# Down product of the wide expert passes turned round, with the result transposed back and scaled on VectorE

## The chip, the cores and the metric

The kernel runs on one core of one Trainium2 chip. The metric is device time in microseconds (us) of one execution, the median of several runs; lower is better. The engines named below are TensorE (PE; its weight loads are the row PEld), VectorE (DVE), ScalarE (ACT), GpSimd (POOL) and SyncE (SP), which work side by side and are ordered by semaphores.

## The reference

One encoder layer on 2048 tokens plus 16 meta tokens, width 1024: a combined projection, windowed attention and a convolution group side by side, an output projection with `w_out`, and then a mixture of experts. The change touches the load of `w_out` and, above all, the experts:

```python
logits = t @ router_w + router_b                   # t: 2048 normed rows of 1024
top_val, top_idx = lax.top_k(logits, 4)            # 4 of 32 experts for each row
gates = softmax(top_val)
xs = t[tok]                                        # rows sorted by expert, 8192 in all
gu = ragged_dot(xs, w_gate_up) + b_gate_up         # 1024 -> 2 x 1024 for each expert
gate, up = minimum(gu[:, :1024], 7), clip(gu[:, 1024:], -7, 7)
act = gate * sigmoid(1.702 * gate) * (up + 1)
y = (ragged_dot(act, w_down) + b_down) * gates     # 1024 -> 1024
out = segment_sum(y, tok)                          # added into the row of each token
```

## The kernel before

Five stages follow each other: `project`, `attend`, `route` (output projection, router, row lists), `plan` (a table of passes) and `experts`. The last takes the largest part of the time.

A **pass** is up to 384 rows of one expert. `plan` sorts the passes into classes by width (`WIDTHS`, 384 down to 192 in steps of 16, L60), widest first; each class has a loop of its own on PE, and the other engines have two loops, one for the wide passes (over 256 rows, `tiles` = 3 tiles of 128 rows, their instructions always 384 columns wide) and one for the narrow ones (2 tiles, 256 columns). With the given inputs there are 32 passes: 13 wide ones, of 384, 368, 352, 336 (two), 320 (two), 304 (two), 288 and 272 (three) rows, and 19 narrow ones.

Every product is made of three float32r matmuls: high by high, high by low part, low by high. So every weight is split first: ACT writes the high half (`high`, L1795) and DVE the difference (`low`, L1936), in halves of a chunk of 512 columns; six chunks make a pass (four of `w_gate_up`, two of `w_down`), and three chunk buffers go round. SP loads a raw half when `low` has freed its buffer (L1701). PE waits for the low half of a chunk with `low_ready` (L1883, L1921).

A pass runs so on PE (`body`, L1911):

- `gate_up` (L1878): 8 groups f of 48 matmuls, weights stationary, the pass's rows moving (as many columns as the pass has rows). Two groups share a chunk. After group f, DVE takes the two results out of PSUM (`take`, L1974 and L1977), ACT makes the sigmoid (L1836), POOL multiplies (L1757), DVE clamps and multiplies (L1984), ACT writes the high part of the activation (L1831) and DVE the low part (L1990). `take(f)` waits for the low part of f - 2.
- the rows of the next pass are turned in between (`turn`, L1864, four transposes each, six of them in a wide pass), and ACT and DVE split them (L1813, L1948).
- `down` (L1898): for each tile of rows and each half of the columns one group of 24 matmuls, the activations stationary and 512 columns of `w_down` moving. That is 6 groups in a wide pass, whatever its width, and 4 in a narrow one. The first group waits at each of its 8 steps for the low part of that activation (`al_ready`, L1904). ACT copies each result out of PSUM with the row's gate as scale (L1853) into `y_rows`.

POOL adds a finished tile of rows to the output with an accumulating indirect DMA (L1782) as soon as both of its halves are there; `landed` (L1773) waits until it has landed, and only then does POOL go on to the multiplications of the next pass. In its loop over the tiles, tile 2 is issued after tile 0 has landed.

In `route`, the eight row blocks of `w_out` are loaded with a semaphore each (`w_loaded`, L1009) and split at steps 1 to 5 of that pipeline (`W_STEPS`): ACT and DVE wait for the block that they take (L1223, L1440), POOL follows DVE (L1135).

## Time and profile before

| | |
|---|---|
| median of 3 runs | 3575.34 us (3574.42 to 3575.49) |
| the profiled execution, its own time | 3579.77 us |
| its span, first to last instruction | 3576.7 us |
| PE busy | 3454.9 us, 97% |
| DVE busy | 2291.2 us, 64% |
| ACT busy | 1571.2 us, 44% |
| POOL busy | 843.5 us, 24% |
| the 19 narrow passes and 13 wide passes | from 1089.3 us to the end of the span |

The span starts with the first instruction and ends with the last; the execution's own time has some 3 us more around it. A busy PE is not a PE at its peak, since matmuls overlap and their ends are modelled: what tells the rate is the distance of the starts. In a timeline row the first number is the start, the second the duration; what stands in square brackets is how long the engine was idle before and what ended that. `x4` means four like instructions merged in one row.

### The profile page before, as it was taken

What the parts mean: (1) busy time and instruction counts of PE and PEld (TensorE: products, weight loads), DVE (VectorE), ACT (ScalarE), POOL (GpSimd) and SP (SyncE); (2) the same over time, 40 slices, a digit from 0 to 9 for tenths busy, and PEclk for the clock granted to TensorE, in tenths of its full rate; (3) what the DMA queues carried; (4) which work ended last, traced back from release to release, by engine and by line L of the source; (5) the groups of instructions that cost most, each with busy time, mean ns of one, the idle gap of its engine ahead of it and who ended that gap; (6) DMA issues with size and microseconds to landing.
All of it is one profiled execution on the core that took longest, in us unless ns stands there. A gap on an engine that the chain in (4) does not pass through costs nothing.

```text
span 3576.7 us, 61949 instructions
## 1 busy us (share of the span) xinstructions
PE 3454.9 (97%) x22274; PEld 3074.9 (86%) x22274; DVE 2291.2 (64%) x3068; ACT 1571.2 (44%) x2240; POOL 843.5 (24%) x817
## 2 busy tenths in 40 slices
PE   8999989979948999999999999999999999999998
PEld 6777766668838999999999999999999999999997
DVE  2299988657755555555556666665666676676775
ACT  2222246656623334333444444444444454454454
POOL 0000033223422222222222233212222222322222
PEclk9999999979968999999999999999999999999999
DMA  3000000032224555555565666667667667667666
GB/s 114 24 18 24 1 25 0 1 101 95 101 77 162 165 157 165 160 159 176 171 181 177 182 193 192 198 209 213 207 204 231 213 215 236 216 214 237 214 216 194
DMA packets 385382, 539.80 MB, mean 151 GB/s; under 512 B 22386, under 2 KB 288627, under 8 KB 385236
## 3 DMA queue, kind: packets, MB, share of 16 engines
q1 hardware_dynamic: 356516, 454.56, 38.8%
q0 software_dynamic: 25712, 82.50, 10.1%
q10 hardware_dynamic: 3040, 1.14, 0.2%
q8 instruction: 82, 1.34, 0.2%
q14 instruction: 32, 0.26, 0.0%
HBM read 478.74 MB, written 59.38 MB: 150 GB/s over the span
## 4 chain that ended last, share of the span: by engine, by line
PE 69%; DMA 0%; issue 0%; DVE 0%; ACTq 0%; ACT 0%; POOLq 0%
PE experts_gu_ps L1893 15%; PE experts_gu_ps L1892 15%; PE experts_gu_ps L1894 15%; PE experts_dn_ps L1908 8%; PE experts_dn_ps L1906 8%; PE experts_dn_ps L1907 8%; PE experts_xt_ps L1871 2%; DMA experts_index<-slot_list 0%; DMA experts_xs<-hn_rows,experts_index 0%; DVE experts_wl L1940 0%; ACTq L1695 0%; DVE experts_xl L1948 0%; ACT experts_xh L1813 0%; POOLq L1608 0%; POOLq L1738 0%
## 5 line engine op out<-in xcount | busy, mean ns | idle before, releaser
L1892 PE MATMUL experts_gu_ps<-experts_xh,experts_wh 128*128 128x256 f32 (+12 forms) x4096 | 1185.7, 289 | 4.0 <-issue 2.4
L1893 PE MATMUL experts_gu_ps<-experts_xl,experts_wh 128*128 128x256 f32 (+12 forms) x4096 | 1186.2, 290 | 0.0
L1894 PE MATMUL experts_gu_ps<-experts_xh,experts_wl 128*128 128x256 f32 (+12 forms) x4096 | 1185.5, 289 | 0.2 <-issue 0.2
L1940 DVE TENSOR_TENSOR experts_wl<-experts_raw,experts_wh 128x2048 fp32r<-128x2048 f32 x388 | 1012.8, 2618 | 195.8 <-ACT experts_wh L1807 195.8
L1892 PEld LDWEIGHTS experts_gu_ps<-experts_xh,experts_wh 128*128 128x128 f32 x4096 | 779.7, 190 | 6.0 <-issue 4.8
L1893 PEld LDWEIGHTS experts_gu_ps<-experts_xl,experts_wh 128*128 128x128 f32 x4096 | 780.2, 190 | 1.2
L1894 PEld LDWEIGHTS experts_gu_ps<-experts_xh,experts_wl 128*128 128x128 f32 x4096 | 779.6, 190 | 0.5 <-issue 0.5
L1807 ACT ACTIVATE experts_wh<-experts_raw 128x2048 fp32r<-128x2048 f32 x388 | 740.4, 1908 | 12.6 <-DMA experts_raw<-in_w_gate_up 11.6
L1974 DVE TENSOR_SCALAR experts_g_act<-experts_gu_ps,bias_gu 128x256 f32<-128x256 f32 (+1 forms) x256 | 137.9, 538 | 632.6 <-PE experts_gu_ps L1894 632.6
L1836 ACT ACTIVATE experts_sg<-experts_g_act 128x256 f32<-128x256 f32 (+1 forms) x256 | 118.3, 462 | 858.9 <-DVE experts_g_act L1974 858.9
L1906 PE MATMUL experts_dn_ps<-experts_wh,experts_ah 128*128 128x512 f32 x1232 | 491.4, 399 | 0.0
L1908 PE MATMUL experts_dn_ps<-experts_wh,experts_al 128*128 128x512 f32 x1232 | 481.8, 391 | 0.0
L1907 PE MATMUL experts_dn_ps<-experts_wl,experts_ah 128*128 128x512 f32 x1232 | 480.1, 390 | 0.0
L1757 POOL TENSOR_TENSOR experts_sg<-experts_g_act,experts_sg 128x256 f32<-128x256 f32 (+1 forms) x256 | 245.5, 959 | 908.4 <-ACT experts_sg L1836 778.8
L198 DVE SCALAR_TENSOR_TENSOR conv<-hc,taps,conv (+2 forms) x480 | 337.1, 767 | 4.5 <-issue 0.2
L1782 POOL DMA_INDIRECT out<-experts_y_rows,experts_kept x77 | 122.2, 1586 | 818.1 <-ACT experts_y_rows L1853 799.3
L1853 ACT ACTIVATE experts_y_rows<-experts_dn_ps,experts_kept 128x512 f32<-128x512 f32 x154 | 106.0, 688 | 386.4 <-PE experts_dn_ps L1908 386.4
L1908 PEld LDWEIGHTS experts_dn_ps<-experts_wh,experts_al 128*128 128x128 f32 x1232 | 231.2, 188 | 50.1
L1907 PEld LDWEIGHTS experts_dn_ps<-experts_wl,experts_ah 128*128 128x128 f32 x1232 | 231.8, 188 | 45.5
L1906 PEld LDWEIGHTS experts_dn_ps<-experts_wh,experts_ah 128*128 128x128 f32 x1232 | 231.5, 188 | 44.4
L448 PE MATMUL project_u_ps<-project_xT,project_w_in 128*128 128x256 f32 (+1 forms) x1152 | 251.0, 374 | 0.0
L448 PEld LDWEIGHTS project_u_ps<-project_xT,project_w_in 128*128 128x128 f32 x1152 | 216.1, 200 | 31.6 <-issue 6.7
(250 smaller groups left out, 3780.7 us busy)
## 6 DMA issues: line engine op xcount, KB each, us to landing
experts_raw<-in_w_gate_up SPq DMA_DIRECT2D x520, 512.0 KB, 4.4
experts_raw<-in_w_down SPq DMA_DIRECT2D x256, 512.0 KB, 4.7
project_x_rows<-in_x SPq DMA_DIRECT2D x16, 512.0 KB, 3.6
route_x_t<-in_x SPq DMA_DIRECT2D x16, 512.0 KB, 4.1
hn_rows<-route_hn SPq DMA_DIRECT2D x16, 512.0 KB, 2.8
out<-route_h2b SPq DMA_DIRECT2D x16, 512.0 KB, 2.6
project_w_in<-in_w_in SPq DMA_DIRECT2D x8, 896.0 KB, 9.4
hn_rows<-attend_zeros SPq DMA_DIRECT2D x3, 512.0 KB
```

Source lines behind the costliest of these rows:

```text
L198: return k.nc.vector.scalar_tensor_tensor(out=k.conv[:, c, ds(first, width)], in0=k.hc[:, c, ds(first + (1 + t), width)], scalar=k.taps[:, ...
L448: return nc.tensor.matmul(u_ps[:, c, half, 0:cols], w_in[:, kk, first:first + P], xT[par][:, kk, 0:cols], start=kk == 0, stop=kk == KD - 1)
L1757: pool.tensor_tensor(sg[f % 2][:, 0:width], g_act[f % 2][:, 0:width], sg[f % 2][:, 0:width], ALU.mult).then_inc(gs_ready, 1)
L1807: nc.scalar.activation(wh[c % 3][:, part * 4:part * 4 + 4, :], raw[of][:, :, :], ACT.Copy) \
L1892: nc.tensor.matmul(o, h[:, kk, at], xh[:, kk, 0:width], start=kk == 0, stop=False)
L1893: nc.tensor.matmul(o, h[:, kk, at], xl[:, kk, 0:width], start=False, stop=False)
L1894: mm = nc.tensor.matmul(o, lo[:, kk, at], xh[:, kk, 0:width], start=False, stop=kk == KD - 1)
L1906: nc.tensor.matmul(o, ah[:, f, at], h[:, f, :], start=f == 0, stop=False)
L1907: nc.tensor.matmul(o, ah[:, f, at], lo[:, f, :], start=False, stop=False)
L1908: mm = nc.tensor.matmul(o, al[:, f, at], h[:, f, :], start=False, stop=f == F - 1)
L1940: nc.vector.tensor_tensor(wl[c % 3][:, ks, :], raw[(2 * c + part) % 3][:, :, :], wh[c % 3][:, ks, :].bitcast(F32), ALU.subtract) \
L1974: nc.vector.tensor_scalar(g_act[f % 2][:, 0:width], gu_ps[:, f % 2, 0, 0:width], bias_gu[:, f, ds(e, 1)], LIMIT, ALU.add, ALU.min) \
```

## The change

In wide passes the down product is made by blocks of 128 output columns: the weights are stationary and the pass's rows move (8 groups of 24 matmuls, each as wide as the pass). The result of a group is a transposed block, so ACT copies it to a buffer `yT` (two of them), PE turns it back with three transposes (`turn_y`) into the part of `gu_ps` that the gate and up products of odd f use, and DVE multiplies by the gates on the way into `y_rows` (`scale_y`). A new wait ahead of f = 1 of `gate_up` keeps these banks apart. All three tiles of `y_rows` are complete only after the eighth block, and POOL's three output DMAs wait for that. Splits of weights for the next pass move to blocks 0, 1, 4 and 5. Narrow passes keep their products; their counters get other steps. In `route` the blocks of `w_out` share a semaphore by step, so that a wait covers all blocks of its step.

```diff
--- before.py
+++ after.py
@@ -1006,7 +1006,12 @@
         lg_ps = ctx.enter_context(nc.psum_tensor("route_lg_ps", [P, 512], F32))
         mv_ps = ctx.enter_context(nc.psum_tensor("route_mv_ps", [P, 512], F32))
 
-        w_loaded = [sem(f"w_loaded{kk}") for kk in range(KD)]
+        W_STEPS = [[], [0], [1, 2], [3, 4], [5, 6], [7]]
+        w_loaded = {}
+        for step in W_STEPS[1:]:
+            w_loaded.update(dict.fromkeys(step, sem(f"w_loaded{step[0]}")))
+        w_parts = {kk: 16 * sum(N_KV if other < GROUP else 1 for step in W_STEPS if kk in step for other in step)
+                   for kk in range(KD)}
         w_high_ready = sem("w_high_ready")
         w_high_odd = sem("w_high_odd")
         w_low_even = sem("w_low_even")
...
@@ -1220,7 +1224,7 @@
                 def weight_high(t, par, m):
                     for kk in weights_at(t):
                         if kk % 2 == 0:
-                            act.wait_ge(w_loaded[kk], 32 if kk < GROUP else 16)
+                            act.wait_ge(w_loaded[kk], w_parts[kk])
                             nc.scalar.activation(w_high[:, kk, :], w_raw[kk][:, :], ACT.Copy).then_inc(w_high_ready, 1)
 
                 pipeline(act, TILES, [(9, copy_gates), (3, root_conv), (8, copy_turned), (6, split_high), (7, square),
...
@@ -1645,7 +1650,8 @@
         g_act = two("g_act", [P, PASS])
         u_act = two("u_act", [P, PASS])
         sg = two("sg", [P, PASS])
-        y_rows = [sb(f"y_rows{t}", [P, D]) for t in range(PT)]
+        y_rows = sb("y_rows", [P, PT, D])
+        yT = two("yT", [P, PASS])
         bias_gu = k.bias_gu
         gu_ps = ctx.enter_context(nc.psum_tensor("experts_gu_ps", [P, 2, 2, 512], F32))
         dn_ps = ctx.enter_context(nc.psum_tensor("experts_dn_ps", [P, 2, 512], F32))
...
@@ -1776,11 +1788,12 @@
                         pool.sem_inc(y_free, 1 if t + 1 < tiles else 1 + PT - tiles)
 
                     for t in range(tiles):
-                        pool.wait_ge(y_ready, p * FULL + (FULL + 2 if t + 1 == tiles else tiles + t + 3))
+                        pool.wait_ge(y_ready, p * DOWN + (DOWN + 2 if tiles == PT or t + 1 == tiles
+                                                          else tiles + t + 3))
                         pool.sem_inc(gather_begun, 1)
 
                         pool.indirect_dma_start(k.out[0], bass.IndirectOffsetOnAxis(ap=kept[:, t, 0:1], axis=0),
-                                                y_rows[t][:, :], None, compute_op=ALU.add).then_inc(y_stored[t], 16)
+                                                y_rows[:, t, :], None, compute_op=ALU.add).then_inc(y_stored[t], 16)
                         if t >= 1:
                             landed(t - 1)
                     landed(tiles - 1)
...
@@ -1843,15 +1857,28 @@
                     x_high(p + 1, 0, tiles)
                     x_high(p + 1, 1, tiles)
                     high(p, CHUNKS - 1, 1, tiles)
+                    if tiles == PT:
+                        for i in range(DOWN):
+                            act.wait_ge(dn_ready, p * DOWN + (i + 1))
+                            if i >= 2:
+                                act.wait_ge(y_turned, p * DOWN + (i - 1))
+                            nc.scalar.activation(yT[i % 2][:, 0:width], dn_ps[:, i % 2, 0:width], ACT.Copy) \
+                              .then_inc(yT_copied, 1)
+                            if i + 2 < FULL:
+                                x_high(p + 1, i + 2, tiles)
+                            if i % 4 < 2:
+                                high(p + 1, i // 4, i % 4, tiles)
+                        return
                     for q in range(2 * tiles):
-                        act.wait_ge(dn_ready, p * FULL + (q + 1))
+                        act.wait_ge(dn_ready, p * DOWN + (q + 1))
 
                         if q == 0:
                             act.wait_ge(y_free, p * PT + 1)
                             act.wait_ge(rows_kept, p + 1)
                         half, t = q // tiles, q % tiles
-                        nc.scalar.activation(y_rows[t][:, half * HALF:(half + 1) * HALF], dn_ps[:, q % 2, :], ACT.Copy,
-                                             scale=kept[:, t, 1:2].bitcast(F32)).then_inc(y_ready, step(q, tiles))
+                        nc.scalar.activation(y_rows[:, t, half * HALF:(half + 1) * HALF], dn_ps[:, q % 2, :], ACT.Copy,
+                                             scale=kept[:, t, 1:2].bitcast(F32)) \
+                          .then_inc(y_ready, down_step(q, tiles))
                         if q + 2 < 2 * tiles:
                             x_high(p + 1, q + 2, tiles)
                         if q < 2 * LEAD:
...
@@ -1885,6 +1912,8 @@
                             f = 2 * c + f2
 
                             pe.wait_ge(gu_taken, p * F + (f + 1))
+                            if f == 1:
+                                pe.wait_ge(y_ready, p * DOWN + 2)
                             for part in range(2):
                                 at = slice(part * 256 + f2 * P, part * 256 + (f2 + 1) * P)
                                 o = gu_ps[:, f2, part, 0:width]
...
@@ -1906,13 +1935,50 @@
                         nc.tensor.matmul(o, ah[:, f, at], h[:, f, :], start=f == 0, stop=False)
                         nc.tensor.matmul(o, ah[:, f, at], lo[:, f, :], start=False, stop=False)
                         mm = nc.tensor.matmul(o, al[:, f, at], h[:, f, :], start=False, stop=f == F - 1)
-                    mm.then_inc(dn_ready, step(q, tiles))
+                    mm.then_inc(dn_ready, down_step(q, tiles))
+
+                def down_columns(p, i, width):
+                    of, at = (4 + i // 4) % 3, slice(i % 4 * P, i % 4 * P + P)
+                    h, lo = wh[of], wl[of]
+                    o = dn_ps[:, i % 2, 0:width]
+                    if i % 4 == 0:
+                        pe.wait_ge(low_ready, p * (2 * CHUNKS) + (2 * (4 + i // 4) + 2 + 3))
+                    pe.wait_ge(yT_copied, p * DOWN + (i + 1))
+                    for f in range(F):
+                        if i == 0:
+                            pe.wait_ge(al_ready, p * F + (f + 3))
+                        nc.tensor.matmul(o, h[:, f, at], ah[:, f, 0:width], start=f == 0, stop=False)
+                        nc.tensor.matmul(o, h[:, f, at], al[:, f, 0:width], start=False, stop=False)
+                        mm = nc.tensor.matmul(o, lo[:, f, at], ah[:, f, 0:width], start=False, stop=f == F - 1)
+                    mm.then_inc(dn_ready, 1)
+
+                def turn_y(p, i, width):
+
+                    pe.wait_ge(yT_copied, p * DOWN + (i + 3))
+                    if i < 2:
+                        pe.wait_ge(gu_taken, p * F + (F + 2))
+                    else:
+                        pe.wait_ge(y_ready, p * DOWN + (i + 1))
+                    for t in range(PT):
+                        rows = min(P, width - t * P)
+                        mm = nc.tensor.transpose(gu_ps[0:rows, 1, i % 2, t * P:(t + 1) * P],
+                                                 yT[i % 2][:, t * P:t * P + rows], k.ident[:, :])
+                    mm.then_inc(y_turned, 1)
 
                 def body(p, width):
                     tiles = PT if width > 2 * P else 2
                     pe.wait_ge(xl_ready, p * FULL + (FULL + 2))
                     gate_up(p, width)
                     turn(p + 1, 0, tiles)
+                    if tiles == PT:
+                        for i in range(DOWN):
+                            if i + 1 < FULL:
+                                turn(p + 1, i + 1, tiles)
+                            down_columns(p, i, width)
+                            if i >= 1:
+                                turn_y(p, i - 1, width)
+                        turn_y(p, DOWN - 1, width)
+                        return
                     for q in range(2 * tiles):
                         half, t = q // tiles, q % tiles
                         if q + 1 < 2 * tiles:
...
@@ -2005,6 +2071,27 @@
                     x_low(p + 1, 1, tiles)
                     low(p, CHUNKS - 1, 0)
                     low(p, CHUNKS - 1, 1)
+
+                    def scale_y(i):
+                        dve.wait_ge(y_turned, p * DOWN + (i + 1))
+                        if i == 0:
+                            dve.wait_ge(y_free, p * PT + 1)
+                            dve.wait_ge(rows_kept, p + 1)
+                        nc.vector.tensor_tensor(
+                            y_rows[:, :, i * P:(i + 1) * P],
+                            gu_ps[:, 1, i % 2, 0:PASS].rearrange("p (t c) -> p t c", c=P),
+                            kept[:, :, 1:2].bitcast(F32).to_broadcast([P, PT, P]), ALU.mult).then_inc(y_ready, 1)
+
+                    if tiles == PT:
+                        for i in range(DOWN):
+                            if i >= 1:
+                                scale_y(i - 1)
+                            if i + 2 < FULL:
+                                x_low(p + 1, i + 2, tiles)
+                            if i % 4 < 2:
+                                low(p + 1, i // 4, i % 4)
+                        scale_y(DOWN - 1)
+                        return
                     for q in range(2 * tiles):
                         if q + 2 < 2 * tiles:
                             x_low(p + 1, q + 2, tiles)
```

## Rows read from the trace of the kernel before

**Rows 1.** The page: PE's busy time, and the chain that ended last by engine.

```profile
PE 3454.9 (97%) x22274; PEld 3074.9 (86%) x22274; DVE 2291.2 (64%) x3068; ACT 1571.2 (44%) x2240; POOL 843.5 (24%) x817
...
PE 69%; DMA 0%; issue 0%; DVE 0%; ACTq 0%; ACT 0%; POOLq 0%
```

**Rows 2.** Windows (PE busy, clock, DMA, GB/s): gate_up at 384, 336, 272; a down.

```profile
1100.00:1157.98 57.98, 57.98 (x336) 1.00 0.40 131
1390.32:1449.20 58.88, 58.88 (x385) 1.00 0.47 137
2030.32:2078.44 48.12, 48.12 (x385) 1.00 0.54 161
2078.44:2113.97 35.53, 35.53 (x170) 1.00 0.75 226
```

**Rows 3.** Timeline of PE: a down stage of 272 rows, first group.

```profile
2245.77 1.04 PE L1871 MATMUL experts_xt_ps<-ident,experts_xs 128*128 128x128 f32 x8
2246.56 0.49 PE L1906 MATMUL experts_dn_ps<-experts_wh,experts_ah 128*128 128x512 f32 x1
...
2251.47 0.39 PE L1906 MATMUL experts_dn_ps<-experts_wh,experts_ah 128*128 128x512 f32 x1
...
2252.15 0.60 PE L1871 MATMUL experts_xt_ps<-ident,experts_xs 128*128 128x128 f32 x4
2252.51 0.48 PE L1906 MATMUL experts_dn_ps<-experts_wh,experts_ah 128*128 128x512 f32 x1
```

**Rows 4.** Timeline of POOL, ACT and DVE, the same stage.

```profile
2247.34 1.23 POOL L1757 TENSOR_TENSOR experts_sg<-experts_g_act,experts_sg 128x384 f32<-128x384 f32 x1 [4.80 <-ACT experts_sg L1836]
...
2249.49 0.53 ACT L1831 ACTIVATE experts_ah<-experts_u_act 128x384 fp32r<-128x384 f32 x1 [1.24 <-DVE experts_u_act L1984]
...
2248.91 0.55 DVE L1984 SCALAR_TENSOR_TENSOR experts_u_act<-experts_u_act,experts_sg 128x384 f32<-128x384 f32 x1
2250.05 0.56 DVE L1990 TENSOR_TENSOR experts_al<-experts_u_act,experts_ah 128x384 fp32r<-128x384 f32 x1 [0.59 <-ACT experts_ah L1831]
2250.53 1.29 DVE L1948 TENSOR_TENSOR experts_xl<-experts_xt_ps,experts_xh 128x512 fp32r<-128x512 f32 x2
2251.74 4.48 DVE L1940 TENSOR_TENSOR experts_wl<-experts_raw,experts_wh 128x2048 fp32r<-128x2048 f32 x2
```

**Rows 5.** Timeline of PE, ACT, POOL: end of a pass, start of the next.

```profile
2113.75 0.39 PE L1908 MATMUL experts_dn_ps<-experts_wh,experts_al 128*128 128x512 f32 x1
...
2114.18 0.69 ACT L1853 ACTIVATE experts_y_rows<-experts_dn_ps,experts_kept 128x512 f32<-128x512 f32 x1 [4.75 <-PE experts_dn_ps L1908]
...
2115.66 1.56 POOL L1782 DMA_INDIRECT out<-experts_y_rows,experts_kept  x1 [3.82 <-ACT experts_y_rows L1853]
2122.51 1.01 POOL L1757 TENSOR_TENSOR experts_sg<-experts_g_act,experts_sg 128x384 f32<-128x384 f32 x1 [5.29 <-DMA out<-experts_y_rows,experts_kept]
```

**Rows 6.** Timeline of DVE in gate_up: part of the step of f = 2.

```profile
2132.34 0.62 DVE L1974 TENSOR_SCALAR experts_g_act<-experts_gu_ps,bias_gu 128x384 f32<-128x384 f32 x1 [0.91 <-PE experts_gu_ps L1894]
...
2133.86 3.10 DVE L1940 TENSOR_TENSOR experts_wl<-experts_raw,experts_wh 128x2048 fp32r<-128x2048 f32 x1
```

**Rows 7.** Timeline of ACT and DVE in route: blocks of w_out.

```profile
731.01 1.06 ACT L1224 ACTIVATE w_high<-route_hn 128x1024 fp32r<-128x1024 f32 x1 [4.80 <-DMA route_hn<-in_w_out]
...
732.10 1.23 DVE L1444 TENSOR_TENSOR w_low<-route_hn,w_high 128x1024 fp32r<-128x1024 f32 x1 [5.45 <-ACT w_high L1224]
```

**Rows 8.** Windows (PE, PEld, DVE, ACT, POOL; clock; DMA), timeline of PE: idle PE.

```profile
1579.20:1581.70 2.50, 0.09 (x2) 0.06 (x1) 0.00 (x0) 0.69 (x1) 0.94 (x1) 1.00 0.74 146
1581.70:1585.10 3.40, 3.40 (x13) 3.40 (x14) 0.00 (x0) 0.00 (x0) 0.62 (x1) 0.51 0.71 102
476.00:485.00 9.00, 5.79 (x48) 4.03 (x47) 8.89 (x18) 5.03 (x17) 3.52 (x7) 1.00 0.49 191
...
482.02 0.94 PE L794 MATMUL attend_s_ps<-attend_k_band,attend_q_block 64*128 64x400 f32 x4 [1.74 <-ACT attend_probs L854]
```

**Rows 9.** All output DMAs (L1782).

```profile
DMA to landing us min/median/max: 6.0/6.4/8.6
```

More of the change, by code:

```diff
@@ L1062, in route @@
         w_conv = a["w_out"][0, ATTN:].rearrange("(c p) n -> c p n", p=P)
-        W_STEPS = [[], [0], [1, 2], [3, 4], [5, 6], [7]]
         b_low = slice(2 * EXPERTS, 3 * EXPERTS)
@@ L1439, in weight_parts @@
                         if kk % 2 == 1:
-                            dve.wait_ge(w_loaded[kk], 32 if kk < GROUP else 16)
+                            dve.wait_ge(w_loaded[kk], w_parts[kk])
                             nc.vector.tensor_copy(w_high[:, kk, :], w_raw[kk][:, :]).then_inc(w_high_odd, 1)
@@ L1622, in experts @@
     FULL = 2 * PT
+    DOWN = D // P
     with ExitStack() as ctx:
@@ L1673, in experts @@
         dn_ready = sem("dn_ready")
+        yT_copied = sem("yT_copied")
+        y_turned = sem("y_turned")
         y_ready = sem("y_ready")
@@ L1683, in step, with down_step @@
             return 1 if q + 1 < 2 * tiles else 1 + FULL - 2 * tiles
+        def down_step(q, tiles):
+            return 1 if q + 1 < 2 * tiles else 1 + DOWN - 2 * tiles
         def groups(eng, engine, body):
@@ L1803, in high @@
                     elif not isinstance(p, int) and c == 1:
-                        act.wait_ge(dn_ready, (p - 1) * FULL + tiles)
+                        act.wait_ge(dn_ready, (p - 1) * DOWN + (DOWN // 2 if tiles == PT else tiles))
                     of = (2 * c + part) % 3
@@ L1820, in _ @@
                 act.sem_inc(y_free, 1)
+                act.sem_inc(yT_copied, 2)
                 for c in range(LEAD):
@@ L1921, in body @@
                             pe.wait_ge(low_ready, p * (2 * CHUNKS) + (2 * (4 + half) + 2 + 3))
-                        pe.wait_ge(y_ready, p * FULL + (q + 1))
+                        pe.wait_ge(y_ready, p * DOWN + (q + 1))
                         down(p, q, tiles)
```

## The prediction, made before the kernel was run

> **What bounds the kernel now.** I read the page first: PE is busy 97% of the span, and the chain that ended last is 69% PE with nothing else above 0% [rows 1]. The waits agree: in the expert stage no PE wait is on another engine. So the time there is the number of PE's starts by their distance, and a change pays only if it shortens that or costs if it opens a gap. The windows give the distance [rows 2]: in gate_up 336 matmuls of 384 columns in 57.98 us (172.6 ns), 384 of 336 in 58.88 (153.3; the count of 385 has one that reaches in from before), 384 of 272 in 48.12 (125.3). A down stage of a 272-row pass takes 35.53 us, the same as at any wide width, since it always moves 512 columns: less 0.79 for the first eight transposes, 4 x 0.36 for the later fours [rows 3] and about 0.1 for each of the five slow first matmuls (0.33 instead of 0.23), 32.8 us are left for 144, 227 ns each.
>
> **The new down product.** 192 matmuls that have gate_up's form (128 weight columns stationary, the pass's rows moving), so I give them gate_up's distance p. Between the measured widths I take straight lines: 368 is 166, 352 is 160, 320 is 146, 304 is 139, 288 is 132 ns. Over the 13 wide passes (two of 336, 320, 304, three of 272) the sum of p is 1.885 us.
>
> Around them, for each wide pass:
> - 24 more transposes at 0.09 (four take 0.36 [rows 3]), 2.16 us, and four more slow first matmuls, 0.4: 2.6 us. The turned-back tile of the last rows may be narrow; I take nothing off.
> - A gap at the start. The last low part of the activations ends at 2250.61, 4.84 us after the last gate_up group [rows 4]; nothing of that chain changes (multiplication on POOL 1.23, product 0.55, high part 0.53, low part 0.56). Before, PE came to the eighth step at 2251.47, 5.70 after [rows 3], and never waited. Now it comes there at 0.79 + 0.09 + 21p: 3.5 us at 272 rows, 4.5 at 384. With 0.15 to start again the gap is 4.12 - 21p: 1.5 us at 272, 0.5 at 384. The second group's transposes then wait some 0.07 for the low part of the rows (end of the first at about 2251.2).
> - A gap at the end. The last block must be copied by ACT before PE turns it back, and nothing is left but the three transposes of the block before. A last matmul that starts at 2113.75 and takes 0.39 lets ACT start at 2114.18, so 0.04 after its end [rows 5]. Here: 0.29 to 0.33 for the matmul, 0.04, a copy of 384 columns (0.69 is the scaled copy of 512, 0.53 a copy of 384 between SBUF tiles [rows 4, 5]; I take 0.5), 0.05, and 0.14 for the weight load: first transpose 1.03 after, against 0.4 without the wait. 0.6 us; between 0.3 and 0.9.
>
> The x transposes stay. So a pass changes by 192p - 32.7 + 2.6 + 4.12 - 21p + 0.07 + 0.6 = 171p - 25.3. That is +4.2 at 384, +0.9 at 336, -3.9 at 272. Over 13: 322.3 - 328.9 = **-6.6 us**. The widest passes lose what the narrow of the wide gain.
>
> **DVE, ACT in the stage.** DVE gets eight scalings (a row of 512 columns out of PSUM is 0.65 [rows 4]; 384 some 0.5 to 0.6), 4.5 us beside lows of 2.24 each. Laid out at 272 rows, where a block lasts 3.0 us plus transposes, each scaling is done a block before PE needs its bank; ACT has 0.5 + 0.6 + 1.9 in the blocks with a split. Both hide behind PE, as do the splits moved to blocks 4 and 5, which gate_up wants only after its second group. The new wait at f = 1 comes 6 us after the last scaling starts: nothing.
>
> **The output DMAs.** Before, two of three were issued inside the down stage. Now all three follow the last scaling. Take E as the start of the next gate_up (2113.98 in [rows 5]). The last one was issued at E + 1.68, and POOL's first multiplication came 6.85 later, held by its landing. Now tile 0 goes at about E + 1.6 (scaling ends 0.1 earlier), tile 2 only after tile 0 has landed, and the multiplication after tile 2: 2 x 6.85, so E + 15.3 instead of about E + 8.5. Who is behind it: at 272 rows a group is 6.0 us. POOL's second multiplication is ready too and follows at once (1.01 each), to 17.3. DVE's product comes after it, because beside POOL's multiplication DVE is held: its low takes 3.10 there [rows 6] against 2.24 alone [rows 4]. Then product 0.5, low 2.3, activation low 0.5, both takes 1.05, product 0.5 (low starts 1.52 after take [rows 6]), to 22.2; POOL's third multiplication 1.0; the low of the second half of chunk 2 by 25.5. PE wants it after four groups, E + 24.06, and starts at 25.6: 1.6 us, at each of the three passes of 272. At 288 (25.4) 0.2, in the first narrow pass (shorter rows, 22.7 to 23) about 1.5, at 304 and wider nothing (26.7 and more). DVE catches up 0.9 us a group [rows 6], so no second wait. Together **+6.5 us**. Without the hold on DVE it would be none.
>
> The Trainium skill (SBUF — State Buffer, section "SBUF: two separate sides") says that the pair of ports which DVE shares with GpSimd is an exclusive lock for whole instructions. By that rule, the trace agrees: a low that waits out most of a multiplication and then runs its 2.24 gives about the 3.10 of [rows 6].
>
> **w_out.** The cast of block 1 waits for block 2 also, which landed at 731.0 when ACT took it; DVE then sat idle until 732.1 [rows 7]. A cast of 0.69 at 731.0 fits before that, and POOL has idle time too. Blocks 3 to 7 had landed when taken. 0; at most +1.
>
> **Sum.** -6.6 + 6.5 = -0.1. The profiled execution had 3579.77 (3576.7 of span and 3.07 around it). In it is one event that the timed runs seem not to have: PE idle for 2.4 us at 1579.2, then 3.4 us at clock 0.51 with 13 matmuls instead of 23 [rows 8], 1.5 us: 3.9 together, and 3579.8 less that is 3575.9, beside the median of 3575.34. So the forecast is **3575 us**, no change that can be told: 0.2%, 7 us, is about what a measurement of this kernel separates from none.
>
> **Rivals.**
> 1. *The output DMAs decide* (slower). A landing is 6.0 to 8.6 us [rows 9], and three now crowd behind each other. With two landings of 8.6 POOL starts at E + 19.7, 4.4 later: gaps of 6.0 x3, 4.6, 3.3 x2, 1.9 x2, 0.6 x2 and 5.9, 40 us; 3575.3 - 6.6 + 40 = 3609. It decides from about E + 16.7. For it: a tight chain, five passes at its edge. Against: few weight loads in those 15 us. Chance 0.22.
> 2. *The low parts come in time* (faster side). If DVE isn't held, the second low ends at about 23.7 and PE doesn't wait: 3568.7; with a shorter end gap (0.3 instead of 0.6) 3565. Chance 0.17.
> 3. *PE's clock falls at the new gaps.* It was at half (1.2 GHz) after the idle 2.4 us at 1579.2; it stayed full after 1.74 us at 482.02 [rows 8]. The new gaps are 1.5 and 0.6. If a slow stretch like that one follows in every wide pass, 13 x 1.5 = 20 us: 3595. Chance 0.05. TensorE: Matmul & The Clock Gate in the Trainium skill ("Part 4: PE-mode transpose") says that transposes don't count as busy for the clock; the change adds 24 a pass beside its gaps, and by that rule this rival gains, but eight transposes in a row ahead of each down stage left the clock full in [rows 2], so I add nothing.
> 4. *The new form doesn't run at gate_up's pace.* Weight loads are a third more; were they the limit it would be seen in gate_up. 0.01.
>
> **Numbers.** The forecast's case 0.55 (3569 to 3582). Range 3566 to 3590: it leaves out the far half of rival 1, some of 3, and little below. Faster 0.14, within 0.2% 0.60, slower 0.26.
>
> **What will show it.** Down stages of about 39.7 us at 384 and 31.6 at 272 instead of 35.5; PE idle some 1.4 us on a low part of the activations and 0.6 on ACT's copy, 13 times each; POOL's first multiplication at E + 15 after wide passes; PE idle on `low` at chunk 2 in the passes of 272 rows and not in the widest. Wrong would be: a distance above gate_up's, waits in the middle of the stage on the scaling, no gap at chunk 2, or a gap also at 320 rows.

## The result: 5.5 us slower, and the profile after

The changed kernel takes **3580.34 us** (median of 20 runs, 3576.97 to 3586.29), the kernel before, measured beside it, 3574.88 (20 runs). The ratio is 1.0014 with a 95% interval of 1.0008 to 1.0021: slower by about 5.5 us. The forecast was no change. The time lies in the range, but it moved where I had said that it wouldn't.

The page of the changed kernel: PE's row, and the chain that ended last [rows 1 before]:

```profile
PE 3435.6 (96%) x23210; PEld 3119.3 (87%) x23210; DVE 2341.5 (65%) x3172; ACT 1570.1 (44%) x2266; POOL 839.2 (23%) x817
...
PE 46%; issue 11%; POOL 6%; DMA 5%; DVE 1%; POOLq 0%; ACT 0%; ACTq 0%; SPq 0%; DVEq 0%
```

PE is busy 19.3 us less in a span of about the same length, and the chain is no longer PE alone. What PE waits for is in its waits (engine, tile, line, releaser: us in total, times, longest); before, the expert stage has none of them but a single 2.4 us of issue, the event in [rows 8]:

```profile
PE experts_dn_ps L1950 <- DVE experts_al L2056: 9.5, 13, 1.0
PE experts_gu_ps L1921 <- issue: 8.2, 13, 1.0
...
PE experts_gu_ps L1964 <- ACT experts_yT L1865: 3.3, 13, 0.3
```

Each comes 13 times, once in every wide pass. The first is the gap that I had put at the start of the stage, the third the one on ACT's copy at its end. The second, 8.2 us, I had not. Windows (length, PE busy, PEld, DVE, ACT, POOL; clock; DMA share, GB/s): the down stage at 384 and 336, then gate_up and down of the first and of the third pass of 272 rows [rows 2 before]:

```profile
1157.93:1198.57 40.64, 39.33 (x242) 38.16 (x240) 24.79 (x26) 17.79 (x22) 1.23 (x1) 1.00 0.50 164
1461.05:1497.73 36.68, 35.60 (x242) 34.50 (x240) 24.23 (x26) 17.57 (x22) 1.23 (x1) 1.00 0.58 191
2037.68:2086.22 48.54, 48.47 (x384) 48.26 (x385) 31.74 (x32) 19.49 (x20) 22.68 (x15) 1.00 0.64 175
2086.22:2118.28 32.06, 30.54 (x242) 29.17 (x240) 24.13 (x26) 17.25 (x22) 1.23 (x1) 1.00 0.67 219
2199.47:2249.13 49.66, 48.74 (x384) 48.52 (x385) 32.12 (x33) 19.49 (x20) 20.86 (x15) 1.00 0.63 176
2249.13:2281.60 32.47, 30.41 (x243) 29.12 (x241) 24.43 (x26) 17.36 (x22) 1.23 (x1) 1.00 0.68 222
```

I had said 39.7 at 384 and 31.6 at 272. The 13 stages are 40.64, 39.53, 38.39, 36.67, 37.24, 35.45, 36.04, 34.13, 34.79, 33.74, 32.06, 32.20 and 32.47: 463.4 us, against 13 x 35.5 = 461.5 before (its idle time at 1579.2 and the half clock behind it, [rows 8], left out here and in the next sum). So +1.9, not -6.6. The gate_up stages grew by 3.25 us in all: 0.41, 0.85 and 1.53 at 272 rows and 0.30 in the first narrow pass, which is 3.1; of the others most grew by 0.1 to 0.2, and those at 352 and 288 were 0.32 and 0.41 shorter. Together +5.15, near the measured 5.5. How far the two may be compared hangs on how many of the timed runs of before have that idle time; see the end of the next part.

The end of a pass of 272 rows, PE, ACT and DVE (start, duration; in brackets the idle time before it and what ended it) [rows 5 before]:

```profile
2197.82 0.29 PE L1952 MATMUL experts_dn_ps<-experts_ah,experts_wl 128*128 128x272 f32 x1
...
2197.95 0.49 PE L1964 MATMUL experts_gu_ps<-ident,experts_yT 128*128 128x128 f32 x3
2198.15 0.49 ACT L1865 ACTIVATE experts_yT<-experts_dn_ps 128x384 f32<-128x384 f32 x1 [2.84 <-PE experts_dn_ps L1952]
...
2198.69 0.55 PE L1964 MATMUL experts_gu_ps<-ident,experts_yT 128*128 128x128 f32 x3 [0.25 <-ACT experts_yT L1865]
2199.28 0.56 DVE L2080 TENSOR_TENSOR experts_y_rows<-experts_gu_ps,experts_kept 128x384 f32<-128x384 f32 x1 [0.24 <-PE experts_gu_ps L1964]
...
2199.47 0.39 PE L1921 MATMUL experts_gu_ps<-experts_xh,experts_wh 128*128 128x272 f32 x1 [0.23 <-issue]
```

The last transposes start 0.87 us after the last matmul. Then PE waits for no engine, and still the next matmul comes 0.78 us later. The page calls that issue. The trace also holds what PE's sequencer (the part of the engine that steps through its instructions) does. Here it is for this place (start, duration, instruction, line):

```
2198.794 0.234 COMPARE_BRANCH       L1996
2199.084 0.031 BRANCH_PREFETCH_HINT L1996
2199.173 0.050 FUSED_REGOPS         L1996
2199.282 0.037 FUSED_REGOPS         L1910
2199.377 0.037 FUSED_REGOPS         L1914
2199.462 0.186 LDWEIGHTS            L1921
```

It is the back edge of the loop over the passes, with the register work for the next pass's semaphore values, about 0.1 us an instruction, 0.3 for the compare-and-branch. Where a class ends, the next bound is loaded too (a TENSOR_LOAD of 0.31 us and three more) and the matmul comes 1.41 us after the transposes (1197.14 to 1198.55 at the end of the first pass). Before, matmuls were queued ahead of all this.

### The profile page after: what moved, and what is told of

Read it like the earlier page. It is cut to its first block, busy times and chain, and to the rows that moved or that the text cites. A ratio compares the mean times of both kernels' runs of the same rounds, so it can differ in the third digit from the quotient of the medians.

```text
span 3577.2 us, 63858 instructions
## 1 busy us (share of the span) xinstructions
PE 3435.6 (96%) x23210; PEld 3119.3 (87%) x23210; DVE 2341.5 (65%) x3172; ACT 1570.1 (44%) x2266; POOL 839.2 (23%) x817
## 4 chain that ended last, share of the span: by engine, by line
PE 46%; issue 11%; POOL 6%; DMA 5%; DVE 1%; POOLq 0%; ACT 0%; ACTq 0%; SPq 0%; DVEq 0%
PE experts_gu_ps L1921 8%; PE experts_gu_ps L1923 8%; PE experts_gu_ps L1922 8%; DMA out<-experts_y_rows,experts_kept 4%; PE experts_dn_ps L1937 4%; PE experts_dn_ps L1935 4%; PE experts_dn_ps L1936 4%; POOL experts_xs L1756 3%; PE experts_dn_ps L1950 3%; PE experts_dn_ps L1952 3%; PE experts_dn_ps L1951 3%; POOL experts_sg L1769 2%; PE experts_xt_ps L1898 2%; PE experts_gu_ps L1964 1%; DMA experts_index<-slot_list 1%
## 5 line engine op out<-in xcount | busy, mean ns | idle before, releaser
L1950 PE MATMUL experts_dn_ps<-experts_ah,experts_wh 128*128 128x272 f32 (+7 forms) x832 | 266.1, 320 | 9.5 <-DVE experts_al L2056 9.5
L1951 PE MATMUL experts_dn_ps<-experts_al,experts_wh 128*128 128x272 f32 (+7 forms) x832 | 255.6, 307 | 0.0
L1952 PE MATMUL experts_dn_ps<-experts_ah,experts_wl 128*128 128x272 f32 (+7 forms) x832 | 255.6, 307 | 0.0
L448 PEld LDWEIGHTS project_u_ps<-project_xT,project_w_in 128*128 128x128 f32 x1152 | 216.1, 200 | 31.6 <-issue 6.7
L1935 PE MATMUL experts_dn_ps<-experts_wh,experts_ah 128*128 128x512 f32 x608 | 242.2, 398 | 0.0
L1937 PE MATMUL experts_dn_ps<-experts_wh,experts_al 128*128 128x512 f32 x608 | 237.7, 391 | 0.0
L1936 PE MATMUL experts_dn_ps<-experts_wl,experts_ah 128*128 128x512 f32 x608 | 236.9, 390 | 0.0
L1756 POOL DMA_INDIRECT experts_xs<-hn_rows,experts_index x80 | 187.8, 2347 | 71.1 <-DMA experts_index<-slot_list 60.8
```

Of the source, the lines that this page charges most:

```text
L448: return nc.tensor.matmul(u_ps[:, c, half, 0:cols], w_in[:, kk, first:first + P], xT[par][:, kk, 0:cols], start=kk == 0, stop=kk == KD - 1)
L1935: nc.tensor.matmul(o, ah[:, f, at], h[:, f, :], start=f == 0, stop=False)
L1936: nc.tensor.matmul(o, ah[:, f, at], lo[:, f, :], start=False, stop=False)
L1937: mm = nc.tensor.matmul(o, al[:, f, at], h[:, f, :], start=False, stop=f == F - 1)
L1950: nc.tensor.matmul(o, h[:, f, at], ah[:, f, 0:width], start=f == 0, stop=False)
L1951: nc.tensor.matmul(o, h[:, f, at], al[:, f, 0:width], start=False, stop=False)
```

## The experiments

Times are medians, and the difference is to the kernel before, measured beside it (after itself: +5.5). "Stages" are the 13 down stages of the wide passes, "after" is the changed kernel.

**1. before_drain**: the kernel before, with PE waiting at the end of each wide pass for the last copy. Theory: a loop end behind a drained queue is paid in full.

```diff
                         down(p, q, tiles)
+                    if tiles == PT:
+                        pe.wait_ge(y_ready, p * FULL + (FULL + 2))
```

> The kernel before, with one wait added on PE at the end of each wide pass: for ACT's last copy out of PSUM (y_ready). Nothing waits behind it but the end of the loop. Code theory (the loop's end in the changed kernel is slower because its loop body is longer and must be fetched): the body is as long as before, so only the copies, 12 us slower.

3619.58 us, **+43.7** (ratio 1.0122, 1.0107 to 1.0138). Both numbers were low. The stages are 37.2 at a back edge and 37.8 to 38.0 at a class end instead of 35.5, one is 41.4: 31 us in all. Another 15 are in gate_up. Two idle times of PE some 3.3 us into the stage, 2.0 at 288 rows and 0.9 in the first narrow pass, also have no engine behind them; an instruction packet of 16 KB had landed 1.4 and 1.2 us before each ended (more on such packets in 12 to 14). Most of the rest is PE's clock, which fell. The waits:

```profile
PE experts_gu_ps L1892 <- issue: 21.9, 9, 5.7
...
PE experts_gu_ps L1892 <- ACT experts_y_rows L1853: 7.9, 5, 1.6
...
PE experts_gu_ps L1894 <- issue: 2.0, 1, 2.0
```

Two windows at the start of gate_up (columns as above):

```profile
1299.34:1302.60 3.26, 3.26 (x11) 3.26 (x12) 0.00 (x0) 0.00 (x0) 0.93 (x1) 0.50 0.60 77
1196.80:1200.20 3.40, 3.40 (x13) 3.40 (x13) 0.00 (x0) 0.00 (x0) 0.00 (x0) 0.51 0.93 142
```

Once the queue is empty the loop end costs what was claimed and more: 1.7 us at a back edge and 2.3 at a class end, PE's wait for the copy included, where 1.4 and 1.9 had been forecast. After the idle times of 2.1 us and more at the pass ends the clock was at half (1.2 GHz) in six of eight cases, after the five of 1.6 in none.

**2. no_last_turn**: the change without turning back its last block (the scaling of that block reads the bank of the block before, so in wide passes the last 128 columns get the values of block 6), so PE goes into the loop end with matmuls queued.

```diff
-                    mm.then_inc(y_turned, 1)
+                    mm.then_inc(y_turned, 2 if i == DOWN - 2 else 1)
...
-                        turn_y(p, DOWN - 1, width)
```

> The changed kernel without turning back its last block of columns (that block of the output gets the values of the block before). PE ends a wide pass on transposes whose wait is long over. Queue theory: the wait of 0.44 us, three transposes of 0.09 and the exposed loop end (0.43 us x5, 1.0 us x8) go, 13 x 0.71 + 10.2 = 19 us less than the changed kernel, about 3561. Code theory: the body is nearly as long, so only 13 x 0.71 = 9 us less, about 3571.

3566.39, **-9.5** (0.9976, 0.9966 to 0.9986). The stages sum to 441.8 us, 21.5 less than after, and the issue row of the loop end is gone. The time lies between the two forecasts, since gate_up grew. One of the waits:

```profile
PE experts_gu_ps L1921 <- DVE experts_wl L2005: 9.7, 5, 2.6
```

PE in the first pass of 272 rows:

```profile
2049.27 0.56 PE L1921 MATMUL experts_gu_ps<-experts_xh,experts_wh 128*128 128x272 f32 x1 [2.63 <-DVE experts_wl L2005]
```

That is the gap at chunk 2 of the prediction, now 9.7 us at five passes (288, three of 272, first narrow), the places I had named. From 2049.33 on the clock was at half for 3.4 us; that matmul took 0.56 us and not 0.39. Gate_up started earlier against the output DMAs: the first of them was issued 2.2 us after the start of gate_up, in the changed kernel 0.5 to 1.3 after. So in the changed kernel the slow loop end had hidden part of this gap. Not all of the difference is the loop end: without the last turn and the wait for its copy gate_up starts another 0.8 us earlier, and no run tells the two apart.

**3. landed_late**: the change, with POOL's waits for the landings moved behind its second multiplication of the next wide pass.

```diff
                         if f == 1:
+                            if tiles == PT and not isinstance(p, int):
+                                for t in range(PT):
+                                    landed(p, t, PT)
```

> The changed kernel with POOL's waits for the landing of a wide pass's output moved behind the second multiplication of the next pass. The changed kernel's trace has gate_up longer by 0.4, 0.8 and 1.5 us in the three passes of 272 rows and by 0.3 in the first narrow one. If those are the output DMAs: 3 us less than the changed kernel (3577), gate_up 48.1 again. If the delay costs what I predicted (6.5 us), part of it hidden elsewhere: 6 us less. If the gaps come from something else (loads of weights): no difference.

3577.26, **+1.4** (1.0005, 0.9996 to 1.0014). POOL in the pass that starts at about 2198, against after, where the first multiplication of the pass at 2199.47 was held to 2214.66:

```profile
2203.07 1.56 POOL L1801 DMA_INDIRECT out<-experts_y_rows,experts_kept  x1 [0.30 <-issue]
2205.72 1.02 POOL L1778 TENSOR_TENSOR experts_sg<-experts_g_act,experts_sg 128x384 f32<-128x384 f32 x1 [1.08 <-ACT experts_sg L1861]
```

The row of after:

```profile
2214.66 1.98 POOL L1769 TENSOR_TENSOR experts_sg<-experts_g_act,experts_sg 128x384 f32<-128x384 f32 x2 [5.37 <-DMA out<-experts_y_rows,experts_kept]
```

All gate_up stages of 272 are 48.23 and the down stages sum to 463.6 (463.4 in after). So the output DMAs cost the change the 3.1 us that its trace shows, as expected.

**4. two_blocks**: the change, with the first two blocks of columns interleaved, so that the late low part is wanted later.

```diff
+                        for steps in (range(F - 2), range(F - 2, F)):
+                            for i in range(2):
+                                down_columns(p, i, width, steps)
```

> The changed kernel with the first two blocks of columns interleaved: six steps of both, then the last two steps of both, so that 18 matmuls more stand ahead of the last low part of the activations; the row transposes that stood between them come after. The trace of the changed kernel has 9.5 us of PE idle on that low part in 13 passes. If it is only order, all of it goes: 9 us less, about 3571. If PE then waits on ACT's first copy or on the rows' low parts instead, it is 3 to 5 us less.

3569.27, **-6.6** (0.9981, 0.9972 to 0.9990). The stages sum to 453.2, 10.2 less. The wait on the low part is gone, that on ACT's copies grew:

```profile
PE experts_gu_ps L1921 <- issue: 8.6, 13, 1.0
PE experts_gu_ps L1965 <- ACT experts_yT L1865: 7.5, 18, 1.7
```

**5. w_out_only**: before, with the grouped waits for w_out alone.

```diff
-                            act.wait_ge(w_loaded[kk], 32 if kk < GROUP else 16)
+                            act.wait_ge(w_loaded[kk], w_parts[kk])
```

> The kernel before with only the w_out part of the change: the blocks of a step share a semaphore. If the cast of block 1 has room in DVE's idle time, as I read it: no difference, first expert matmul at 1089 us. If POOL is late with its low part and PE's output projection waits for it: up to 1 us slower.

3576.65, **+0.7** (1.0003, 0.9994 to 1.0012): nothing. The first matmul of the experts starts at 1089.1, before at 1089.3.

**6. turned_304**: the new form for passes of at most 304 rows, the old one above.

```diff
+                    turned = 2 * P < width <= TURNED_W
...
-                    if tiles == PT:
+                    if turned:
```

> The changed kernel with the new down product only in passes of 304 rows and fewer (six passes); the seven wider ones go by row tiles as before. By the traces: six down stages of 199 us in sum instead of 213, and 3.5 us of gaps in the gate_up after them: 10 us less than before, about 3565. If what I lost were a fixed cost of the change (code, queues) and not one of each pass, it would be nearer to 3575.

3563.63, **-12.3** (0.9969, 0.9957 to 0.9981). The six stages are 34.1, 34.6, 33.8, 32.0, 32.1 and 32.5, the others 35.5 but for one of 37.2 at 368 rows, with an idle time of the kind of 12 to 14.

**7 and 8. both_all, all_three_320**: edits 3 and 4 together at all widths; then these with the new form up to 320 rows.

```diff
+TURNED_W = 320
...
+                                    landed(p, t, PT)
...
+                        for steps in (range(F - 2), range(F - 2, F)):
```

> The changed kernel with the first two blocks interleaved and POOL's landing waits late, in all wide passes. Each alone took 11 and 3 us off. If they are independent: 9 to 10 us less than before, 3566, with gate_up of 48.2 us at 272 rows. If the landing waits matter more once the stage is shorter, 12 us less.

> Both of these, and the new down product only in passes of 320 rows and fewer (eight passes). By the stages of the run with two blocks interleaved, eight stages of 264 us instead of 284, 1 us of slow first matmuls in gate_up: 19 us less than before, about 3556, faster than either kernel. The loop end still shows in each of these eight passes (0.4 us at a back edge, 1.0 at a class's end); if it also fell on the old-form passes it would be 5 us more.

both_all: 3564.41, **-11.5** (0.9969, 0.9956 to 0.9981), between its two cases of 9 to 10 and of 12. all_three_320: 3562.65, **-13.3** (0.9963, 0.9950 to 0.9977), 5.7 us short of its 19. Its trace shows where. PE at the end of the second 304 pass:

```profile
1934.55 0.55 PE L1986 MATMUL experts_gu_ps<-ident,experts_yT 128*128 128x128 f32 x3 [0.25 <-ACT experts_yT L1883]
1940.27 0.60 PE L1942 MATMUL experts_gu_ps<-experts_xh,experts_wh 128*128 128x288 f32 x1 [5.17 <-issue]
```

The window behind it, at half clock:

```profile
1940.27:1946.00 5.73, 5.73 (x24) 5.73 (x25) 0.00 (x0) 0.00 (x0) 1.56 (x1) 0.51 1.06 201
```

**9. dummy_tail**: the change, with three matmuls whose output nobody reads behind the last transposes of each wide pass. If the loop end is only hidden by queued work, they cost nothing.

```diff
                         turn_y(p, DOWN - 1, width)
+                        for f in range(3):
+                            nc.tensor.matmul(dn_ps[:, 0, 0:width], wh[5 % 3][:, f, 0:P], ah[:, f, 0:width], start=f == 0,
+                                             stop=f == 2)
```

> The changed kernel with three more matmuls at the end of each wide pass, behind the last transposes; their result is not used. They add 13 x 0.45 = 6 us of PE work. Queue theory: they run while the sequencer loads registers, compares and branches, and use up the idle time that was there (0.43 us at a back edge, 1.0 at a class's end): no change against the changed kernel, with PE's idle time before the first gate_up matmul down from 8.2 us to 3. Code theory (the loop's end costs by itself, whatever is queued): the idle time stays at 8 us and the time grows by 6 us.

3578.40, **+3.2** (1.0009, 1.0000 to 1.0018): no growth over after. One of the waits:

```profile
PE experts_gu_ps L1921 <- issue: 3.5, 8, 0.6
```

PE at the same pass end as above:

```profile
2199.90 0.55 PE L1964 MATMUL experts_gu_ps<-ident,experts_yT 128*128 128x128 f32 x3 [0.25 <-ACT experts_yT L1865]
2200.20 0.63 PE L1982 MATMUL experts_dn_ps<-experts_ah,experts_wh 128*128 128x272 f32 x3
2200.69 0.39 PE L1921 MATMUL experts_gu_ps<-experts_xh,experts_wh 128*128 128x272 f32 x1
```

From the transposes to gate_up it is 0.79 us with the three matmuls, 0.78 without. They filled the sequencer's time.

**10. before_early_wait**: as 1, but for the last copy but one, long done when PE has run out its queue.

```diff
+                    if tiles == PT:
+                        pe.wait_ge(y_ready, p * FULL + (FULL + 1))
```

> The kernel before with the wait of the first experiment at the same place, but for ACT's last copy but one, which is over some 4 us earlier. Queue theory: the wait never holds PE, its queue stays full over the loop's end: the same time as before, down stages of 35.5 us. If a further wait at the end of a pass costs by itself, some of the 22 us or more of the first experiment stays.

3576.81, **+1.6** (1.0003, 0.9994 to 1.0012), stages 35.5 but for the one of 37.9 at the class end of [rows 8]. A wait as such costs nothing; that it empties the queue does.

**11. all_three_304**: edits 3 and 4 with the new form up to 304 rows (`TURNED_W = 304` in 8).

> Two blocks interleaved, landing waits late, and the new down product only in passes of 304 rows and fewer. The run with 320 came out at 3562.7 where the stages gave 3556, and its trace has an idle of 5.2 us before the first matmul of the 288 class and a stretch at half clock after it. If that is by chance of that layout of the code: 3559 here (six stages of 194 us instead of 213 and no such idle). If every form with three kinds of passes has it: 3563 again.

3559.59, **-15.6** (0.9954, 0.9940 to 0.9967), as expected. PE's longest wait is now in the middle of the down stage, on ACT's copy (11 times, 1.9 us at most). In ACT's program the splits of the next pass stand between the copies, and ahead of a copy ACT waits there for a raw half that hasn't landed: 4.59 us in a pass of 272 rows of the version that 14 adds.

```profile
2241.36 1.91 ACT L1836 ACTIVATE experts_wh<-experts_raw 128x2048 fp32r<-128x2048 f32 x1 [4.59 <-DMA experts_raw<-in_w_gate_up]
2243.17 0.47 ACT L1883 ACTIVATE experts_yT<-experts_dn_ps 128x384 f32<-128x384 f32 x1
```

From 1100 us on, ACT's waits on raw halves of the gate_up weights are 38.3 us in all in the changed kernel (13 times), 3.4 before; there none of them reaches PE as a longer wait on the copy (0.3 us at most). Whether a later place for these splits would win more was not tried.

**12 to 14. The odd long idle at a class end.** In seven of the traces so far PE's sequencer stands still for 1.5 to 4.4 us at one class end, in one of them at two; before's 2.4 us of idle PE at 1579.2 [rows 8] is such a case. The sequencer's records of all_three_320 at the one shown in 8, with the packet of the instruction queue between:

```
1935.452 0.038 MOVE                 L2025
1937.415 0.875 packet of 16384 bytes, instruction queue q8
1939.872 0.036 BRANCH_PREFETCH_HINT L2025
```

Between the first and the last it is otherwise 0.1 us. In each of the eight places such a packet lands 1.3 to 1.6 us before the sequencer goes on. To test that, waits on a semaphore that is already up were put ahead of the experts, where PE is idle: 128 in the kernel before, 256 in it, 128 in the version of 11.

```diff
+                for _ in range(128):
+                    pe.wait_ge(banks_cleared, 2)
                 for q in range(FULL):
                     turn(0, q, PT)
```

> The kernel before with 128 more waits of PE on a semaphore that is already up, ahead of its first transposes of the expert stage, where PE is idle for 30 us: they move all of PE's code behind them by 128 instructions, half of one 16 KB fetch. Theory (late instruction page): the idle 2.2 to 2.4 us at the end of the 336 class stands in each trace right behind a 16 KB instruction packet that lands 1.3 to 1.6 us before PE's sequencer goes on. It then depends on where the class's code lies in the page: with half a page of shift it is gone at the 336 end, and may turn up at another class end. The packets of the first pass (1107.4, 1129.3) come some 11 us earlier. Rival (it is the traffic or the work at that place): the idle stays at the 336 end. Both: time within 0.2% of before.

> The same with 256 such waits, a whole fetch of 16 KB. Theory (late instruction page): the code lies in the pages as before, so the idle of 2.2 to 2.4 us at the end of the 336 class is there again, with its packet 1.3 to 1.6 us ahead. Rival (the shift of the first expert work in time by the added waits decides): gone as in the run with 128. Time within 0.2% of before.

> The version with the new form up to 304 rows, two blocks interleaved and the landings awaited late, with 128 such waits. Theory (late instruction page): its idle of 2.3 us at the end of the 368 class is gone from there; without another one in its place the time is 3556 to 3559, against 3559.6; with one at another class end, 3559 to 3563. Rival: the idle stays at the 368 end.

before_half_page: 3572.60, **-3.5** (0.9989, 0.9979 to 0.9999), all 13 stages 35.5 and no such idle. all_three_304_half_page: **3557.12, -19.0** (0.9944, 0.9927 to 0.9960), the fastest of all; its 2.3 us are gone from the end of 368 and no other of the kind came, though PE waited 2.69 us on ACT's copy in the third pass of 272 rows, with 3.4 us of half clock behind it. before_whole_page: 3577.45, +1.4 (1.0003, 0.9993 to 1.0012), with the idle at the end of another class (352 rows), a packet that landed 1.6 us ahead of it and a half clock behind it:

```profile
1391.80 0.42 PE L1894 MATMUL experts_gu_ps<-experts_xh,experts_wh 128*128 128x336 f32 x1 [1.85 <-issue]
```

So the idle goes with where the code lies and not with the work at the place, and such a packet stands at each; before_drain has it at the same class end as before, though 17 us later. But 256 waits didn't bring it back to its old place, and in before_half_page the packets of the first pass came 3 and 0 us earlier instead of 11 (5 and 2, counted from the first expert matmul): by which rule a class end meets it stays open.

So does how many of the timed runs have it. The median of before lies well below its profiled execution (3574.88 against 3579.77), which speaks for few; but before_half_page, without it in its profile, is 3.5 us faster than before, which speaks for most. If most have it, the changed kernel, whose profile has none, is some 9 us slower than a before without it, and the 5.15 us of its stages explain little more than half of that. So the agreement of 5.15 with 5.5 proves little by itself; what the loop end costs rests on the starts in the traces and on runs 1, 2, 9 and 10.

## Why the prediction was wrong

**The step that failed: the end of the pass.** It held one term, 0.6 us for PE's wait on ACT's copy. That wait is 0.44 us start to start (5.7 in all, predicted 7.8). What I left out is that it comes last: PE's queue is then empty, and the back edge of the loop, with the registers of the next pass, is paid in the open. It adds to the distance of the starts 0.4 to 0.5 us at five back edges and 1.0 to 1.2 at eight class ends, **10.5 us** by starts (8.2 by the waits). In before the same loop end stood behind queued matmuls of 0.227 us each, so I saw issue at 0% in [rows 1] and took it for free. I had asked "what is late next" of every other engine, and not of PE's own sequencer. Runs 1 and 10 show it on the old kernel, 2 and 9 on the new. (That no PE wait of the expert stage was on another engine wasn't quite so either: before its first pass PE waited 1.6 and 1.3 us on `experts_xl` and 30 on the gathered rows. The change touches none of these.)

**The start of the stage** was right in kind. PE at 272 rows:

```profile
2172.15 0.39 PE L1950 MATMUL experts_dn_ps<-experts_ah,experts_wh 128*128 128x272 f32 x1 [0.98 <-DVE experts_al L2056]
```

The low part ends 4.84 us after gate_up, as in [rows 4], and the matmul follows at 4.88: 0.04 to start again, not 0.15. In all 11.6 us instead of 14.0.

**The distance** of the new matmuls was right: 173 ns at 384, 153 at 336, 125 at 272, gate_up's own. The break-even with the old form is then where 171p - 25.3 is zero with the loop end added, between 320 (35.45 and 36.04 against 35.5) and 304 rows (34.13 and 34.79). Some 2.5 us of the stages remain, a net of small terms that I haven't told apart; among them three transposes took 0.33 where I had 0.27, and the matmuls at 368 rows came 168 ns apart where I had 166.

**The sum** of the wide stages missed by 8.5: +10.5 for the loop end, -2.4 and -2.1 for the two gaps, +2.5 for the rest.

**The output DMAs** were right in their working and half in size. POOL's multiplication came at E + 15.2 in the third pass of 272 rows (I had 15.3), at 14.3 and 14.8 in the first two and at 14.7 in the first narrow one; DVE's low beside it took 3.12 us, and PE waited at chunk 2 in the second and third pass of 272 rows, while the first and the first narrow pass grew by 0.41 and 0.30. The third:

```profile
2215.77 1.28 DVE L2050 SCALAR_TENSOR_TENSOR experts_u_act<-experts_u_act,experts_sg 128x384 f32<-128x384 f32 x1 [2.71 <-POOL experts_sg L1769]
2216.98 2.28 DVE L2006 TENSOR_TENSOR experts_wl<-experts_raw,experts_wh 128x2048 fp32r<-128x2048 f32 x1
...
2221.47 3.12 DVE L2006 TENSOR_TENSOR experts_wl<-experts_raw,experts_wh 128x2048 fp32r<-128x2048 f32 x1
...
2224.71 0.39 PE L1921 MATMUL experts_gu_ps<-experts_xh,experts_wh 128*128 128x272 f32 x1 [0.92 <-DVE experts_wl L2006]
```

3.1 us instead of 6.5. The mis-sized term is E, the start of gate_up, to which everything was referred: I had the first store at E + 1.6, and it came at 0.5 to 1.3, since the open loop end puts E later. Run 2, where E is earlier, has 9.7. So two errors stood against each other, 10.5 us left out at the loop end and 3.4 too much here; that the forecast missed by only 5 us is in part luck.

**The rest.** w_out was 0, as said (run 5). Rival 1 did not decide, rival 2 neither. Rival 3, the clock, has no case in the changed kernel: it is 1.00 in all six windows above, with idle times of up to 1.0 us in the wide passes and 48 transposes a pass. The rule of the Trainium skill (TensorE: Matmul & The Clock Gate, "Part 4: PE-mode transpose"), that transposes don't count as busy, thus took nothing here. In run 1, with gaps twice as long, the rival came true at six of the pass ends, and in run 2 once, after 2.63 us at chunk 2.

## What to carry to other kernels

Look at what stands last in a loop body: a wait for another engine there empties the queue, and the whole loop end comes on the path, 0.4 us at a back edge and 1.0 to 1.2 us where a bound is loaded. Put work of the next round that is ready behind that wait, or the wait ahead of the last block (run 9 shows that matmuls there cost nothing, run 10 that an early wait does not; no run did it with useful work). A form whose price goes with the width is worth having only where the width is small: the same change limited to 304 rows, with two groups interleaved over the late operand and the landings awaited late, turned 5.5 us lost into 15.6 won.

## What the runs showed of the hardware

- PE's sequencer took about 0.1 us for each register instruction of the loop end, 0.3 for the compare-and-branch and 0.31 for a TENSOR_LOAD. That work cost time only where a wait had emptied PE's queue (10.5 us in after, nothing in before_early_wait).
- At some class ends PE's sequencer stood still for 1.5 to 4.4 us: a 16 KB instruction packet landed, and it went on 1.3 to 1.6 us later (nine places in eight traces). The Trainium skill (Runtime: NRT & Kernel Launch, "Instruction fetch mechanics") says that a taken branch to code outside the fetched pages forces a fetch before execution goes on. By that rule, the traces agree.
- Half clock for 3.4 to 6.8 us went with idle times of 1.85 us (before_whole_page), of 2.63 (no_last_turn) and 2.69 (all_three_304_half_page), and with six of the eight from 2.1 us up in before_drain. The clock stayed full after those of 1.6 us there, 1.74 in [rows 8], 1.87 and 2.31 in all_three_304 and 1.95 in no_last_turn. So the length of the idle time alone doesn't decide it.
